# A four-layer decoder trunk on eight cores: modulation products with the conditioning vectors stationary, two weight tiles at a time, and a last projection with two sum banks

## The chip, the cores and the metric

The kernel runs on all eight cores of one Trainium2 chip. Each core works on one prompt sequence of 2048 positions and on 16 of the 128 sample rows; the weights are the same for all, and the cores do not talk to each other. The metric is the device time of the slowest core in microseconds (us).

## The reference, cut to what matters

Four layers run over the prompt and the sample rows:

```python
mod = silu(c) @ w_ada + b_ada                 # per sequence: shift, scale, gate
h = rmsnorm(x) * norm_g * (1 + scale) + shift
p = h @ w_in                                  # 12 parts of 512 or 1024 columns
y_a = a_b * conv3(a_c * a_h) * silu(a_g)
y_b = gelu(b_u) * spatial_gate(layernorm(gelu(b_v))) * silu(b_g)
y_c = pooled(c_x) @ pool_w ... * silu(c_g)
merged = sum(sigmoid(m_i) * (y_i @ w_branch[i]) for i in a, b, c)
x = x + gate * (merged @ w_out)
# after layer 4: y = rmsnorm(x) * final_g
```

The modulation `mod` is the small part that the change is about: per core only 17 conditioning vectors (one of the prompt, 16 of the samples) meet a weight of 1024 x 3072 in each layer. The products with `w_in`, `w_branch` and `w_out` are the large part. Outputs are the final x and some states.

## The kernel before

**Tiling.** x is held transposed, features on the 128 partitions in 8 chunks (`kc`), positions along the free axis. Each layer l is done in two halves: h = 0 is the positions 0 to 1023 in two sequence tiles of 512, h = 1 the rest in three, of 384, 384 and 272 columns (256 positions and the 16 sample rows). The loops are written for each engine by hand, and a planner (class `Plan`) walks the same steps once to number the semaphores, the sum banks, the temporary buffers and the weight slots.

**Order of one unit (l, h)** on TensorE (PE): the value projection; four convolution groups (m = 0 to 3), each with a weight tile of its own; the pooled branch; the products of the spatial gate with its two weight tiles; then the *merge loop*, and the output projection with two weight tiles. The merge loop runs over the column blocks j = 0 to 7, inside it over the sequence tiles ti, inside that over three branches br. A step (j, ti) is called unit step u and counted through: in h = 0 u = 2j + ti, in h = 1 u = 3j + ti. For each branch PE makes a gate product of eight matmuls (line 573) and a branch product of four (line 764).

**The weight ring.** Weights are streamed: 160 main tiles and 24 modulation tiles, each 128 x 4096 and 1 MB in the chip's memory as bf16, cast on the way from float32. They go into four slots. Every tile gets a number f in the order in which PE first uses it, and goes into slot f mod 4. GpSimd (POOL) issues the transfers in this order, each as soon as fill f - 4 has been used for the last time (`fill_end`, line 1472 and on; the issue is line 1476). In the merge loop the blocks of 128 x 128 lie in the order in which they are used: 36 blocks for each j (12 for each branch), 32 blocks in a tile. So the nine merge tiles (here 0 to 8; tile m holds the blocks 32m to 32m + 31) do not end where a column block ends, and each serves all the sequence tiles of its j.

**The modulation.** A layer has six modulation tiles of four chunks each: 0 and 1 for the shift, 2 and 3 for the scale, 4 and 5 for the gate. `ada(l, t)` (line 582) multiplies one: for each of four chunks eight matmuls with the weight block stationary and the 17 conditioning vectors moving, into one bank set aside for small sums (`side`). VectorE's `modulation` (line 1096) adds the bias. The first four blocks of layer 0 lie in the start; the others are put at places in the units (`ada_places`): "A" after the second convolution group, "C" after the pooled branch, "UG" ahead of the merge loop, "Mu" after unit step u. Before, each place has one tile; in the layers after 0, three places in each half.

**Sum banks.** PSUM has eight banks of 512 columns: seven in a ring for everything, and `side`.

**The end.** The last unit's output projection (line 809) goes over four sequence tiles (384, 272, 256 and 128 columns; `LAST_TILES`). For each of them the squares of x are summed by PE into `side` (line 798), ScalarE makes the factor out of the sum (`factor`, lines 987 and 989), and the final scaling is done by ScalarE and GpSimd for the first two tiles and half of the third, and by VectorE (line 1457) for the rest, after all of its additions. SyncE issues the outputs, that of the sample rows last.

Of the kernel before, what the change touches and what calls it, by code (L numbers as in the profile page):

```python
# [7 lines left out]
F32 = mybir.dt.float32  # L8
# [100 lines left out]
def on_gpsimd(t, kc):  # L109

    return t < 2 or (t == 2 and kc >= KC // 2)
# [7 lines left out]
class Plan:  # L119
# [4 lines left out]
    def __init__(self, nl):  # L124
        self.nl = nl
        self.total = {}
        self.at = {}
        self.taken = {ring: [] for ring in RINGS}
        self.place = {}
        self.freed = {}  # L130
        self.fill = {}
        self.fill_end = []
        self.steps()
# [69 lines left out]
    def ada(self, l, t):  # L203

        self.group("p_mod", (l, t), ("mod", l, t), (self.use("a", l, t),), ring="side")
        self.mark("mod", l, t)
# [32 lines left out]
    def unit(self, l, h):  # L239
# [121 lines left out]
        if (l, h) != (self.nl - 1, 1):  # L361
            for q in range(2):
                f = use("m", l, h, T_WO + q)
                for ti in range(len(tiles)):
                    for j in range(4 * q, 4 * q + 4):
                        group("p_wo", (l, h, j, ti), ("xw", l, h, j, ti), (f,))
                        mark("xw", l, h, j, ti)
            return
        for i, (t, j) in enumerate(LAST_ORDER):
            f = use("m", l, h, T_WO + j // 4)  # L370
            group("p_last", (t, j), ("x_last", t, j), (f,))
            mark("x_last", t, j)
            self.take("sq", "sq_last", (t, j), ("p_sq_last", t, j))
            mark("sq_last", t, j)
            if i >= LAST_LAG:
                self.last_sum(*LAST_ORDER[i - LAST_LAG])
        for t, j in LAST_ORDER[-LAST_LAG:]:
            self.last_sum(t, j)
        for t in range(len(LAST_TILES)):
            for kc in range(KC):  # L380
                if on_gpsimd(t, kc):
                    mark("xg", t, kc)
                mark("fg" if on_gpsimd(t, kc) else "fy", 1, t, kc)

    def last_sum(self, t, j):
        if j == 0:
            self.take("side", "p_ms_last", (t,), ("ln_last", t))
        self.mark("p_sq_last", t, j)
        if j == KC - 1:
            self.marks(("ln_last", "rstd_last"), t)  # L390


class Prog:
# [40 lines left out]
    def landed(self, *k):  # L434
        f = self.P.fill[k]
        return self.w_in[f % NSLOT], 16 * (f // NSLOT + 1)

# [55 lines left out]
    def alloc(self):  # L493
# [22 lines left out]
        self.scb = sb("scb", [128, KC, N1], BF16)  # L516
# [13 lines left out]
        self.hs = sb("hs", [128, KC, NS])  # L530
# [10 lines left out]
        self.slots = [sb("slot%d" % i, [128, 4096], BF16) for i in range(NSLOT)]  # L541
# [19 lines left out]
    def pe(self, e):  # L561
# [232 lines left out]
        def last_sum(t, j):  # L794
            n = LAST_TILES[t][1]
            bk = bank("p_ms_last", t, ring="side") if j == 0 else got("side", "p_ms_last", t)
# [21 lines left out]
    def act(self, e):  # L818
# [165 lines left out]
        def factor(t):  # L984
            c0, n, n_p = LAST_TILES[t]
            e.wait_ge(*at("p_sq_last", t, KC - 1))
            e.activation(out=self.nwb[:, 0:n], in_=got("side", "p_ms_last", t)[:, 0:n], func=AF.Ln, bias=self.epsc[:, 0:1], scale=1.0 / D).then_inc(S["ln_last"], 1)
# [4 lines left out]
        def scaled_by_gain(t, kc):  # L992
            if on_gpsimd(t, kc):
                c0, n, n_p = LAST_TILES[t]
                x = self.xT[:, kc, HALF + c0:HALF + c0 + n]
                e.wait_ge(*at("sq_last", t, kc))
                e.activation(out=x, in_=x, func=AF.Identity, bias=0.0, scale=self.col(O_FG + kc)).then_inc(S["xg"], 1)
# [3 lines left out]
        for i, (t, j) in enumerate(LAST_ORDER):  # L1001
# [6 lines left out]
            if t and j >= LAST_LAG - 1:  # L1008
                for kc in share(j - LAST_LAG + 1, KC - LAST_LAG + 1, KC):
                    scaled_by_gain(t - 1, kc)  # L1010
# [4 lines left out]
    def dve(self, e):  # L1015
# [55 lines left out]
        def scaled(l, h, ti, kc):  # L1071
# [6 lines left out]
            if n > n_p and kc == KC - 1:  # L1078
# [4 lines left out]
                e.tensor_tensor(out=self.hT[:, :, HALF:HW], in0=self.hs[:, :, :], in1=self.modT[:, l % 2, 0:8, 1:N1], op=ALU.add).then_inc(S["hs"], 1)  # L1083

# [5 lines left out]
        def modulation(l, t):  # L1090

            bk = got("side", "p_mod", l, t)[:, 0:4 * N1].rearrange("p (a b) -> p a b", a=4)
            o = self.modT[:, l % 2, 4 * t:4 * t + 4, :]
            e.wait_ge(*at("p_mod", l, t))
            if t < 4:
                e.tensor_tensor(out=o, in0=bk, in1=self.colsT[:, O_BA + l * 24 + 4 * t:O_BA + l * 24 + 4 * t + 4].unsqueeze(2).broadcast_to([128, 4, N1]),
                                op=ALU.add).then_inc(S["mod"], 1)
            else:
                e.scalar_tensor_tensor(out=o, in0=bk, scalar=0.5, in1=self.bah[:, l, 4 * t - 16:4 * t - 12].unsqueeze(2).broadcast_to([128, 4, N1]),
                                       op0=ALU.mult, op1=ALU.add).then_inc(S["mod"], 1)  # L1100
            if t == 3:
                ng = self.colsT[:, O_NG + l * 8:O_NG + (l + 1) * 8]
                e.wait_ge(*at("mod", l, t))
                e.scalar_tensor_tensor(out=self.gsP[:, :], in0=self.modT[:, l % 2, 8:16, 0], scalar=1.0, in1=ng, op0=ALU.add, op1=ALU.mult)
                step(e.scalar_tensor_tensor(out=self.gsS[:, :, :], in0=self.modT[:, l % 2, 8:16, 1:N1], scalar=1.0,
                                            in1=ng.unsqueeze(2).broadcast_to([128, 8, NS]), op0=ALU.add, op1=ALU.mult), "d_mod")


        cc, th = self.rings["tmp"][0][:, 0:KC * N1], self.rings["tmp"][1][:, 0:KC * N1]
        e.memset(self.ones[:, :], 1.0).then_inc(S["ones_set"], 1)  # L1110
        for sm in self.rings["small"]:
# [6 lines left out]
        e.tensor_scalar(out=self.scb[:, :, :].rearrange("p a b -> p (a b)"), in0=th, scalar1=0.5, scalar2=None, op0=ALU.mult).then_inc(S["scb"], 1)  # L1118
# [376 lines left out]
    def sp(self, e):  # L1495
# [49 lines left out]
        e.dma_start(out=d["ys"][:, :, :], in_=self.xT[:, :, SEQ:SEQ + NS]).then_inc(S["y_out"], 16)  # L1545
        e.wait_ge(S["y_out"], outs + 16)
# [11 lines left out]
def _build_streams(w_ada, w_in, w_branch, w_out):  # L1558
# [3 lines left out]
    for l in range(L):  # L1562
        a4 = w_ada[l].reshape(8, 128, 24, 128).transpose(0, 2, 1, 3)
        bl = [a4[kc, 4 * t + c] for t in range(NT_ADA) for kc in range(8) for c in range(4)]
# [98 lines left out]
```

## Time and profile before

| | before |
|---|---|
| runs shown (us) | 2690.8, 2774.7, 2369.9; median 2690.8 |
| profiled execution | 2369.9 us, span 2367.9 us on its slowest core (core 5) |
| spans of the eight cores | 2361.9 to 2367.9 us |
| granted TensorE clock, mean of a core | 0.994 to 0.999 |
| TensorE (PE) busy | 2322.1 us, 98% |
| VectorE (DVE) busy | 1624.6 us, 69% |
| ScalarE (ACT) busy | 857.5 us, 36% |
| GpSimd (POOL) busy | 117.9 us, 5% |
| weight transfers | 184 of 1 MB; 48% of the DMA engines' time |

Times in the rows are microseconds from the start of the span. A row of the timeline gives the start, the length, engine, line of the kernel, operation, output <- inputs, shape and count; in brackets the idle time ahead of it and what ended it. Rows of matmuls that follow each other overlap: the length has the way of the last result in it, so the time that PE spends on a group is the distance to the next row's start. The granted clock is a share of 2.4 GHz: 0.50 is 1.2 GHz.

### The profile page before, as it was taken

To read this page: it belongs to the slowest core of one execution; us is meant where nothing else is said; L and a number is where in the kernel's file an instruction comes from. 1 tells how busy PE (TensorE), PEld (TensorE's weight loads), DVE (VectorE), ACT (ScalarE), POOL (GpSimd) and SP (SyncE) were. 2 spreads that over 40 slices of the span, in tenths; PEclk is the share of its full clock that TensorE was granted. 3 is DMA by queue.
4 is the path that set the end of the run, shared out by engine and by line. 5 is a ranking of instruction groups with operands and counts; after the bars stand their busy time and mean duration, and the time that the engine had idled before them with its cause. 6 is when DMAs were issued, how large, how long until landed. Compare 5 with 4: busy or idle time off the path is not lost.

```text
span 2367.9 us, 44174 instructions; the slowest of 8 cores (2361.9 to 2367.9 us)
## 1 busy us (share of the span) xinstructions
PE 2322.1 (98%) x14324; PEld 1298.4 (55%) x14324; DVE 1624.6 (69%) x3296; ACT 857.5 (36%) x1606; POOL 117.9 (5%) x213
## 2 busy tenths in 40 slices
PE   5999999999999999999999999999999999999997
PEld 2444446666544445666654444566664444466665
DVE  4776676866767667776676667776676766768775
ACT  3433233433334323343233333343333433334334
POOL 0000000000000000000000000000000000000002
PEclk9999999999999999999999999999999999999999
DMA  9864555655455355564444546465453443545443
GB/s 182 149 148 84 99 111 97 98 92 90 90 90 90 72 94 96 84 111 89 83 79 88 91 74 121 71 91 99 90 90 72 73 73 71 106 77 74 79 94 115
DMA packets 54718, 223.50 MB, mean 94 GB/s; under 512 B 15008, under 2 KB 23072, under 8 KB 30944
## 3 DMA queue, kind: packets, MB, share of 16 engines
q0 software_dynamic: 27216, 194.52, 47.7%
q1 hardware_dynamic: 27280, 26.15, 3.8%
q8 instruction: 122, 2.00, 0.3%
q14 instruction: 100, 0.82, 0.1%
HBM read 405.14 MB, written 12.00 MB: 176 GB/s over the span
## 4 chain that ended last, share of the span: by engine, by line
PE 93%; DVE 3%; DMA 2%; issue 1%; ACT 1%; DVEq 0%; SPq 0%; ACTq 0%; POOLq 0%
PE bk L573 63%; PE bk L764 14%; PE bk L782 8%; PE bk L656 5%; DMA sb_xT<-xp 1%; PE bk L809 1%; PE side L582 1%; PE bk L598 1%; PE bk L727 1%; DMA sb_slot<-wa 0%; DVE sb_tmp L1142 0%; DVE sb_pm L1150 0%; DVE sb_xT L1165 0%; DVE sb_tmp L1043 0%; DVE sb_tmp L1372 0%
## 5 line engine op out<-in xcount | busy, mean ns | idle before, releaser
L573 PE MATMUL bk<-sb_hT,sb_slot 128*128 128x512 bf16 (+2 forms) x8960 | 1658.3, 338 | 2.7 <-DVE sb_tmp L1265 0.7
L573 PEld LDWEIGHTS bk<-sb_hT,sb_slot 128*128 128x128 bf16 x8960 | 872.5, 98 | 688.8 <-issue 8.5
L976 ACT ACTIVATE sb_tmp<-bk 128x512 f32<-128x512 f32 (+2 forms) x480 | 247.2, 515 | 696.0 <-PE bk L573 632.0
L1372 DVE SCALAR_TENSOR_TENSOR sb_tmp<-sb_tmp,bk 128x512 f32<-128x512 f32 (+2 forms) x480 | 277.6, 583 | 299.8 <-PE bk L764 259.7
L782 PE MATMUL bk<-sb_mg,sb_slot 128*128 128x512 bf16 (+2 forms) x1088 | 196.3, 343 | 0.0
L1476 POOL DMA_DIRECT2D sb_slot<-wm x160 | 85.3, 533 | 1928.2 <-PE bk L573 1430.2
L782 PEld LDWEIGHTS bk<-sb_mg,sb_slot 128*128 128x128 bf16 x1088 | 106.5, 98 | 88.7
L929 ACT ACTIVATE sb_tmp<-sb_zbuf,sb_colsT 128x512 f32<-128x512 f32 (+2 forms) x80 | 58.2, 728 | 234.0 <-DVE sb_zbuf L1256 234.0
L764 PE MATMUL bk<-sb_yC,sb_slot 128*128 128x384 bf16 (+2 forms) x640 | 137.8, 338 | 0.0
L764 PE MATMUL bk<-sb_yB,sb_slot 128*128 128x384 bf16 (+2 forms) x640 | 137.8, 338 | 0.0
L764 PE MATMUL bk<-sb_yA,sb_slot 128*128 128x384 bf16 (+2 forms) x640 | 137.8, 338 | 0.0
L842 ACT ACTIVATE sb_hT<-sb_tmp,sb_modT 128x384 bf16<-128x384 f32 (+2 forms) x144 | 87.3, 626 | 116.8 <-DVE sb_tmp L1076 116.8
L656 PE MATMUL bk<-sb_slot,sb_hT 128*128 128x512 bf16 (+1 forms) x544 | 120.2, 379 | 0.0
L1379 DVE TENSOR_TENSOR sb_mg<-sb_tmp,sb_tmp 128x512 bf16<-128x512 f32 (+2 forms) x160 | 94.3, 589 | 29.4 <-DVE sb_tmp L1372 29.4
L1379 DVE TENSOR_TENSOR sb_tmp<-sb_tmp,sb_tmp 128x512 f32<-128x512 f32 (+2 forms) x160 | 94.2, 589 | 17.4 <-DVE sb_tmp L1372 0.9
L1423 DVE SCALAR_TENSOR_TENSOR sb_xT<-bk,sb_modT,sb_xT 128x512 f32<-128x512 f32 (+2 forms) x136 | 88.8, 655 | 22.6 <-PE bk L782 21.9
L1260 DVE SCALAR_TENSOR_TENSOR sb_tmp<-sb_zbuf,sb_colsT,sb_tmp 128x512 f32<-128x512 f32 (+2 forms) x80 | 51.5, 644 | 61.6 <-ACT sb_tmp L929 61.4
L764 PEld LDWEIGHTS bk<-sb_yB,sb_slot 128*128 128x128 bf16 x640 | 62.6, 98 | 49.1
L764 PEld LDWEIGHTS bk<-sb_yC,sb_slot 128*128 128x128 bf16 x640 | 62.6, 98 | 49.1
L764 PEld LDWEIGHTS bk<-sb_yA,sb_slot 128*128 128x128 bf16 x640 | 62.6, 98 | 49.1
L656 PEld LDWEIGHTS bk<-sb_slot,sb_hT 128*128 128x128 bf16 (+1 forms) x544 | 52.6, 97 | 64.6 <-issue 2.1
L1076 DVE SCALAR_TENSOR_TENSOR sb_tmp<-sb_xT,sb_gsP,sb_rstd 128x384 f32<-128x384 f32 (+2 forms) x144 | 87.3, 625 | 0.0
(158 smaller groups left out, 1755.8 us busy)
## 6 DMA issues: line engine op xcount, KB each, us to landing
sb_slot<-wm POOLq DMA_DIRECT2D x160, 1024.0 KB, 9.0
sb_slot<-wa POOLq DMA_DIRECT2D x24, 1024.0 KB, 8.6
yp<-sb_xT SPq DMA_DIRECT2D x4, 1024.0 KB, 10.0
sb_xT<-xp SPq DMA_DIRECT2D x3, 1024.0 KB, 28.2
sb_xT<-xp SPq DMA_DIRECT2D x2, 1536.0 KB, 22.8
sb_xT<-xp SPq DMA_DIRECT2D x1, 2048.0 KB, 11.4
sb_lnv<-lnv SPq DMA_DIRECT2D x8, 256.0 KB, 10.1
yp<-sb_xT SPq DMA_DIRECT2D x4, 512.0 KB, 3.0
```

The costliest lines, as they stand in the source:

```text
L573: ins = e.matmul(bk, weights(kc), self.hT[:, kc, c0:c0 + wd], start=kc == 0, stop=kc == KC - 1)
L656: ins = e.matmul(bk[0:rows, :], self.hT[:, kc, c0:c0 + rows], w[:, kc * 512:(kc + 1) * 512], start=kc == 0, stop=kc == KC - 1)
L764: ins = e.matmul(bk[:, 0:n], block(base + 8 + k4), self.yb[br][:, k4, c0:c0 + n], start=k4 == 0, stop=k4 == 3)
L782: ins = e.matmul(bk[:, 0:n], w[:, b * 128:(b + 1) * 128], self.mg[:, kc, c0:c0 + n], start=kc == 0, stop=kc == KC - 1)
L842: e.activation(out=self.hT[:, kc, c0:c0 + n_p], in_=got("tmp", "hx", l, h, ti, kc)[:, 0:n_p], func=AF.Identity, bias=self.modT[:, l % 2, k ...
L929: e.activation(out=acc[:, 0:n_p], in_=self.zbuf[m % 2][:, 2 + c0:2 + c0 + n_p], func=AF.Identity, bias=cb, scale=w2).then_inc(S["a_cv"], 1)
L976: e.activation(out=gt[:, 0:n], in_=got("bank", "p_gt", *k)[:, 0:n], func=AF.Tanh, scale=0.5).then_inc(S["gt"], 1)
L1076: e.scalar_tensor_tensor(out=t[:, 0:n_p], in0=self.xT[:, kc, x0:x0 + n_p], scalar=self.gsP[:, kc:kc + 1], in1=self.rstd[:, c0:c0 + n_p], o ...
L1372: e.scalar_tensor_tensor(out=gt[:, 0:n], in0=gt[:, 0:n], scalar=1.0, in1=got("bank", "p_br", *k)[:, 0:n], op0=ALU.add, op1=ALU.mult).then_ ...
L1379: e.tensor_tensor(out=o, in0=acc[:, 0:n], in1=gt[:, 0:n], op=ALU.add).then_inc(S["mg"], 1)
L1423: e.scalar_tensor_tensor(out=self.xT[:, j, x0:x0 + n_p], in0=bk[:, 0:n_p], scalar=self.modT[:, l % 2, 16 + j, 0:1], in1=self.xT[:, j, x0:x ...
L1476: e.dma_start(out=self.slots[f % NSLOT][:, :], in_=src).then_inc(self.w_in[f % NSLOT], 16)
```

## The change

It changes three things.

1. *Modulation.* The conditioning vectors (padded from 17 to 32 columns, `scb`) become the stationary operand, in each of the four groups of 32 columns of the array, and the weights the moving one. A call takes one or two weight tiles; in a pair each matmul streams 2 x 128 columns from two slots. The host lays the blocks out so that column group q makes the features 32q to 32q + 31 of each chunk. The sums then lie with the vectors on the partitions, and VectorE transposes 32 x 32 blocks into `modr` ahead of the bias.
2. *Places.* The modulation tiles outside the start go in pairs, each pair at one place, and two tiles next to each other in the ring of four slots.
3. *The end.* Sums of the odd sequence tiles go into a bank of the ring, the last projection takes turns on the six others; VectorE's final scalings are partly put between its additions; ScalarE, VectorE and GpSimd share them in another way; the sample output is issued with the second tile.

```diff
 def ada_places(l, h, nl):
     if l == 0 and h == 0:
-        at = {"A": (0, 4), "M2": (0, 5), "M6": (1, 0), "M10": (1, 1)}
+        at = {"M3": (0, 4, 5), "M10": (1, 0, 1)}
     elif l == 0:
-        at = {"A": (1, 2), "C": (1, 3), "UG": (1, 4), "M6": (1, 5)}
+        at = {"A": (1, 2, 3), "M6": (1, 4, 5)}
+    elif h == 0:
+        at = {"M6": (l + 1, 0, 1)}
     else:
-        at = {"A": (l + 1, 3 * h), "C": (l + 1, 3 * h + 1), "M6": (l + 1, 3 * h + 2)}
+        at = {"A": (l + 1, 2, 3), "M6": (l + 1, 4, 5)}
...
-        def ada(l, t):
-            w = slot("a", l, t)
-            bk = bank("p_mod", l, t, ring="side")
-            e.wait_ge(*landed("a", l, t))
-            for c in range(4):
-                for kc in range(KC):
-                    ins = e.matmul(bk[:, c * N1:(c + 1) * N1], w[:, (kc * 4 + c) * 128:(kc * 4 + c + 1) * 128], self.scb[:, kc, :],
-                                   start=kc == 0, stop=kc == KC - 1)
+        def ada(l, *ts):
+            bk = bank("p_mod", l, ts[0], ring="side")
+            for t in ts:
+                e.wait_ge(*landed("a", l, t))
...
+            for kc in range(KC):
+                for q in range(4):
+                    c0 = (kc * 4 + q) * 128
+                    ins = e.matmul(bk[q * 32:(q + 1) * 32, 0:n * 128].rearrange("p (a b) -> p a b", a=n), self.scb[:, kc, :],
+                                   self.slab[:, at_slot[0]:at_slot[-1] + 1:pitch, c0:c0 + 128],
+                                   start=kc == 0, stop=kc == KC - 1, tile_position=(0, q * 32))
             ins.then_inc(S["p_mod"], 1)
...
+            e.wait_ge(*at("p_mod", l, ts[0]))
+            e.transpose(out=self.modr[:, 0:n * 128], in_=got("side", "p_mod", l, ts[0])[:, 0:n * 128]).then_inc(S["mod_t"], 1)
+            e.wait_ge(*at("mod_t", l, ts[0]))
...
+            e.wait_ge(*at("mod", l, ts[-1]))
...
                 e.tensor_tensor(out=self.hT[:, :, HALF:HW], in0=self.hs[:, :, :], in1=self.modT[:, l % 2, 0:8, 1:N1], op=ALU.add).then_inc(S["hs"], 1)
+                e.wait_ge(*at("hs", l))
...
 def on_gpsimd(t, kc):
-    return t < 2 or (t == 2 and kc >= KC // 2)
+    return t == 0 or (t < 3 and kc < KC // 2)
...
+def finals_behind(t, j):
+    if t == 2 and j >= KC // 2:
+        return [(1, j)]
+    if (t, j) == (3, KC - 1):
+        return [(2, kc) for kc in range(KC // 2, KC)]
+    return []
...
+    def take_last(self, kind, key, freed_by):
+        m = len(self.taken["last"])
+        n = self.base + 1 + m % 6
...
         for t, j in LAST_ORDER:
             last_add(t, j)
-        for t in range(len(LAST_TILES)):
-            for kc in range(KC):
-                if not on_gpsimd(t, kc):
-                    last_final(t, kc)
+            for t2, kc in finals_behind(t, j):
+                last_final(t2, kc)
+        c0, n, n_p = LAST_TILES[3]
+        x = self.xT[:, 0:KC // 2, HALF + c0:HALF + c0 + n]
...
+        e.tensor_tensor(out=x, in0=x, in1=self.rstd[:, c0:c0 + n].unsqueeze(1).broadcast_to([128, KC // 2, n]), op=ALU.mult).then_inc(S["fy"], 1)
+        for kc in range(KC // 2, KC):
+            last_final(3, kc)
```

## Rows read from the trace of the kernel before

**Rows 1.** The page: busy time of each engine, its share, its instructions.
```profile
PE 2322.1 (98%) x14324; PEld 1298.4 (55%) x14324; DVE 1624.6 (69%) x3296; ACT 857.5 (36%) x1606; POOL 117.9 (5%) x213
```

**Rows 2.** Waits of PE: waiter <- waited for: us in total, times, longest.
```profile
PE side L798 <- ACT sb_nwb L987: 2.8, 3, 1.2
...
PE side L582 <- DMA sb_slot<-wa: 1.1, 1, 1.1
```

**Rows 3.** Timeline of PE, layer 0, h = 1, merge loop j 1 to 4.
```profile
502.31 0.63 PE L764 MATMUL bk<-sb_yB,sb_slot 128*128 128x272 bf16 x4
...
508.62 0.96 PE L582 MATMUL side<-sb_scb,sb_slot 128*128 128x17 bf16 x32
509.44 1.46 PE L573 MATMUL bk<-sb_hT,sb_slot 128*128 128x384 bf16 x8
...
518.07 1.09 PE L573 MATMUL bk<-sb_hT,sb_slot 128*128 128x272 bf16 x8
...
521.41 1.46 PE L573 MATMUL bk<-sb_hT,sb_slot 128*128 128x384 bf16 x8
522.71 0.81 PE L764 MATMUL bk<-sb_yC,sb_slot 128*128 128x384 bf16 x4
...
533.47 0.63 PE L764 MATMUL bk<-sb_yC,sb_slot 128*128 128x272 bf16 x4
...
537.28 1.46 PE L573 MATMUL bk<-sb_hT,sb_slot 128*128 128x384 bf16 x8
```

**Rows 4.** Timeline of PE, layer 1, h = 0: the spatial gate's products.
```profile
728.13 1.08 PE L727 MATMUL bk<-sb_wsT,sb_vb 128*64 128x128 bf16 x32
```

**Rows 5.** Timeline of POOL: issues of weight transfers, layer 0 and layer 1.
```profile
223.95 0.53 POOL L1476 DMA_DIRECT2D sb_slot<-wa  x1 [13.45 <-PE bk L764]
...
503.01 0.53 POOL L1476 DMA_DIRECT2D sb_slot<-wm  x1 [15.56 <-PE bk L573]
...
518.77 0.53 POOL L1476 DMA_DIRECT2D sb_slot<-wm  x1 [14.70 <-PE bk L764]
534.18 1.05 POOL L1476 DMA_DIRECT2D sb_slot<-wm  x2 [14.88 <-PE bk L573]
...
818.29 0.53 POOL L1476 DMA_DIRECT2D sb_slot<-wm  x1 [14.96 <-PE bk L573]
833.99 1.06 POOL L1476 DMA_DIRECT2D sb_slot<-wm  x2 [15.18 <-PE bk L573]
```

**Rows 6.** Weight transfers to landing: all 184; those issued at 503.01 and 223.95.
```profile
DMA to landing us min/median/max: 8.1/8.8/29.9
...
sb_slot<-wm POOLq DMA_DIRECT2D x1, 1024.0 KB, 8.7
...
sb_slot<-wa POOLq DMA_DIRECT2D x1, 1024.0 KB, 10.7
```

**Rows 7.** Timeline of PE, layer 0, h = 0, after unit step 6.
```profile
234.82 0.96 PE L582 MATMUL side<-sb_scb,sb_slot 128*128 128x17 bf16 x32 [1.06 <-DMA sb_slot<-wa]
```

**Rows 8.** Timeline of PE, layer 1, h = 0, start of j = 5.
```profile
836.74 1.89 PE L573 MATMUL bk<-sb_hT,sb_slot 128*128 128x512 bf16 x8
...
839.33 1.89 PE L573 MATMUL bk<-sb_hT,sb_slot 128*128 128x512 bf16 x8
```

**Rows 9.** Windows, core 0: busy us (count) of PE PEld DVE ACT POOL, granted clock.
```profile
20.00:30.00 10.00, 2.31 (x6) 0.49 (x5) 3.00 (x5) 2.36 (x5) 0.00 (x0) 0.50 1.03 177
...
39.50:40.00 0.50, 0.50 (x3) 0.25 (x2) 0.50 (x2) 0.50 (x2) 0.00 (x0) 0.71 1.10 164
```

**Rows 10.** Timeline of PE, core 0, at the start.
```profile
34.43 6.25 PE L608 MATMUL bk<-sb_ones 128*128 128x512 bf16 x16
```

**Rows 11.** Timeline of DVE, copies out of sum banks in the start.
```profile
66.75 2.48 DVE L1178 COPY sb_rawg<-bk 128x512 f32<-128x512 f32 x4
```

**Rows 12.** Timeline of DVE and ACT at the end.
```profile
2356.49 5.73 DVE L1457 SCALAR_TENSOR_TENSOR sb_xT<-sb_xT,sb_colsT,sb_rstd 128x256 f32<-128x256 f32 x12
...
2358.31 0.31 ACT L989 ACTIVATE sb_rstd<-sb_nwb 128x128 f32<-128x128 f32 x1
```

More of the change, by code:

```diff
@@ L128, in __init__ @@
         self.taken = {ring: [] for ring in RINGS}
+        self.taken["last"] = []
         self.place = {}
@@ L201, in steps, with ada @@
                 self.unit(l, h)
-    def ada(self, l, t):
-        self.group("p_mod", (l, t), ("mod", l, t), (self.use("a", l, t),), ring="side")
-        self.mark("mod", l, t)
+    def ada(self, l, *ts):
+        self.group("p_mod", (l, ts[0]), ("mod_t", l, ts[0]), tuple(self.use("a", l, t) for t in ts), ring="side")
+        self.mark("mod_t", l, ts[0])
+        for t in ts:
+            self.mark("mod", l, t)
     def squares(self, l, h, ti, kcs):
@@ L368, in unit @@
             return
+        self.base = len(self.taken["bank"])
         for i, (t, j) in enumerate(LAST_ORDER):
             f = use("m", l, h, T_WO + j // 4)
-            group("p_last", (t, j), ("x_last", t, j), (f,))
+            self.take_last("p_last", (t, j), ("x_last", t, j))
+            mark("p_last", t, j)
+            self.fill_end[f] = ("p_last", t, j)
             mark("x_last", t, j)
@@ L380, in unit @@
             for kc in range(KC):
+                if on_gpsimd(t, kc) or (t == 3 and kc < KC // 2):
+                    mark("xg", t, kc)
                 if on_gpsimd(t, kc):
-                    mark("xg", t, kc)
-                mark("fg" if on_gpsimd(t, kc) else "fy", 1, t, kc)
+                    mark("fg", 1, t, kc)
+        for t, j in LAST_ORDER:
+            for t2, kc in finals_behind(t, j):
+                mark("fy", 1, t2, kc)
+        for kc in range(KC // 2 - 1, KC):
+            mark("fy", 1, 3, kc)
+    def take_last(self, kind, key, freed_by):
+        m = len(self.taken["last"])
+        n = self.base + 1 + m % 6
+        self.place[("bank", kind) + key] = n % RINGS["bank"]
+        self.freed[("bank", kind) + key] = self.taken["bank"][n - RINGS["bank"]] if m < 6 else self.taken["last"][m - 6]
+        self.taken["last"].append(freed_by)
     def last_sum(self, t, j):
-        if j == 0:
+        if j == 0 and t % 2 == 0:
             self.take("side", "p_ms_last", (t,), ("ln_last", t))
+        elif j == 0:
+            self.place[("bank", "p_ms_last", t)] = self.base % RINGS["bank"]
+            self.freed[("bank", "p_ms_last", t)] = ("ln_last", 1) if t == 3 else self.taken["bank"][self.base - RINGS["bank"]]
         self.mark("p_sq_last", t, j)
@@ L436, in landed, with held @@
         return self.w_in[f % NSLOT], 16 * (f // NSLOT + 1)
+    def held(self, l, ts):
+        return sorted((self.P.fill[("a", l, t)] % NSLOT, t) for t in ts)
     def col(self, off):
@@ L529, in alloc @@
         self.smp = sb("smp", [128, 2, NS])
[L530 removed]
+        self.hs = self.over("hs", [128, KC, NS], F32, "modr")
         self.xT = sb("xT", [128, KC, SEQ + NS])
@@ L795, in last_sum @@
             n = LAST_TILES[t][1]
-            bk = bank("p_ms_last", t, ring="side") if j == 0 else got("side", "p_ms_last", t)
+            ring = "bank" if t % 2 else "side"
+            bk = bank("p_ms_last", t, ring=ring) if j == 0 else got(ring, "p_ms_last", t)
             e.wait_ge(*at("sq_last", t, j))
@@ L1007, in act @@
                 factor(t - 1)
-            if t and j >= LAST_LAG - 1:
-                for kc in share(j - LAST_LAG + 1, KC - LAST_LAG + 1, KC):
-                    scaled_by_gain(t - 1, kc)
+            if j and on_gpsimd(t, j - 1):
+                scaled_by_gain(t, j - 1)
+            if j == KC - 1 and on_gpsimd(t, j):
+                scaled_by_gain(t, j)
+            if t == 3 and j in (4, 5):
+                scaled_by_gain(t, j - 4)
+        scaled_by_gain(3, 2)
+        scaled_by_gain(3, 3)
         factor(len(LAST_TILES) - 1)
```

69 lines of the change are left out of this document (41 added, 28 removed).

## The prediction

> **What bounds the kernel now.** I read the page first, then TensorE's waits, then single stretches in order of time. The page says that TensorE (PE) is busy for 98% of the span [rows 1]; outside the first 45 us its waits are small, the two that matter here being 2.8 us for ScalarE's logarithm at the end and 1.1 us, once, for a weight tile [rows 2]. So a PE microsecond added or removed between start and tail is a microsecond of the kernel, and every weight tile must land before PE asks for it. The cover for that is the ring of four slots: fill f is issued by GpSimd only when fill f-4 has been used up.
>
> The profiled execution took 2369.9 us (span 2367.9). That is the lowest of the three runs shown; their median, 2690.8, is 13.5% higher, from executions in which the chip ran slower. My sum and my range are for the profiled kind. A change under 2% (47 us) cannot be told from none here.
>
> **Part 1, the modulation products.** One block of 32 products takes PE from 508.62 to 509.44, 0.82 us [rows 3]; 24 of them are 19.7 us. They are replaced by 10 pairs and 4 singles. In a pair 32 products stream 256 columns each, to four column groups. No row has four groups; the nearest has two, 64 columns wide: 32 products of 128 columns in 1.08 us with the way of the last result, 34 ns each [rows 4], where 128 columns at 2.4 GHz are 53 ns: two groups do run side by side. With four side by side a pair is 8 x 107 ns = 0.85 us and a single 0.43; one after another, 3.4 and 1.7 us. I take 0.95 and 0.55, near the first end, since the two-group row overlaps nearly fully: 9.5 + 2.2 = 11.7 us, a gain of 8.0. The ends are a gain of 9.5 and a loss of 21.
>
> A product of 17 columns now takes 0.82 / 32 = 26 ns, well over its 7 ns of streaming. The Trainium skill, TensorEngine Tiling (Array Packing), section "Instruction Overhead", gives every product an overhead of some 60 cycles however narrow it is; the row agrees (62 cycles of 2.4 GHz). By that floor a single block could not go under 0.8 us, and an estimate from the page makes the gain 7.0 instead of 8.0. Whether products in different groups pay it one after another, no row shows; the sum keeps 8.0.
>
> **Part 2, two tiles in the ring at once.** Before, one modulation tile stood between main tiles. Now two do, next to each other, and the slots they free go to later fills, not to the next one. The next two main tiles each have only one main tile's worth of PE work as cover, less what the sequence tiles share. This I count event by event on the old clock, for the seven such places that lie in the merge loop. Merge tile m holds blocks 32m to 32m+31; for (column block j, sequence tile, branch b) the gate uses blocks 36j+12b to +7 and the branch product the next four.
>
> From PE's end of use to GpSimd's issue is 0.70 us (533.47 to 534.18). A transfer lands 8.1 us after issue at the least, 8.8 in the median; the one at 503.01 took 8.7, and one with another issued right behind it 10.7 [rows 5, 6]. PE starts 0.17 us after a landing (223.95 + 10.7 = 234.65, start 234.82) [rows 6, 7]. That place, layer 0 after unit 6, is the proof that this ring can stall PE.
>
> *Second half (h = 1), pair after unit 6, in layers 0, 1 and 2.* (a) The second modulation tile waits for merge tile 1 (gate of j=1, last tile, b=2, at 502.31), so is issued at 503.01 and usable at 511.88; PE asks at 508.62: 3.3 us. (b) Merge tile 4 waits for tile 2, whose end issued at 518.77; usable 527.64, asked for by the branch product of (3, 0, 1) at 522.71: 4.9. (c) Merge tile 5 waits for tile 3, released at 534.18, with two more fills right behind it: usable 545.05, asked for by the fifth product of the gate that starts at 537.28, so at 537.93: 7.1. Sum 15.3, times three 45.9 us [rows 3, 5, 6]. Each stall shifts all that follows, the releases too, so they add.
>
> *First half (h = 0), pair after unit 6, layers 1 and 2.* Tile 5 is now released at 818.29 and usable at 827.16. The gate of (5, 0, 1) starts at 839.33; that of (4, 0, 1) is six steps of 2.59 us (836.74 to 839.33) earlier, and its fifth product 0.86 later, 824.65: stall 2.5. Tile 6 is released at 833.99, two fills behind it, usable 844.86, asked for at 839.33: 5.5. Together 8.0, times two 16.1 us [rows 5, 8]. The second modulation tile itself has 10.4 us of cover for 9.6: no stall.
>
> *Layer 0, first half*, pairs after units 3 and 10. In steps of 2.59 us the distance from release to need is 6.9 us four times; twice alone (0.71 + 8.7 + 0.17 = 9.6) and twice followed (11.6): 2 x (2.7 + 4.7) = 14.8, less the 1.2 us that PE lost there before: 13.6.
>
> The pairs after the second convolution group in h = 1 stand between main tiles that no sequence tile shares: 96 products each, two thirds of them at 1.30 us for eight (521.41 to 522.71) [rows 3] and the rest a little shorter, so 13 us of cover or more for at most 11.6: nothing. Sum of part 2: 45.9 + 16.1 + 13.6 = 75.6 us. With 8.3 and 9.9 for the landings it is 65; with 13.3 for each that is followed, 93.
>
> **Part 3, the clock after a stall.** The old kernel never stalls PE for 3 us after the start, so this is bounded. On core 0 the granted clock reads 0.50 from 20 to 30 us, the lower level of 1.2 GHz, with PE sparsely used, and is back in the slice from 39.5, after dense products from 34.43 [rows 9, 10]: 5.3 us at half rate, 2.7 lost. Seventeen new stalls of 2.5 us or more; ten are over 4.5. The cost is between nothing and 46 us. No row decides, and I take half of what the ten would cost, 14 us.
>
> **Part 4, VectorE.** Each block adds a transpose from the sum bank, waits for it and ends with a wait. The nearest rows are copies of 128x512 out of a bank at 2.48 / 4 = 0.62 us [rows 11]; a transpose of 128 columns is four times narrower, so 0.2 to 0.6, and 0.5 with its two waits. In the merge loop that is hidden: PE runs ahead by seven banks, and at these places it stands still anyway. At the start it is not hidden: four singles lie in the chain from the first norm to the first full layer, 4 x 0.5 = 2.0 us (1 to 4). Queued behind the first is the scaling of x, and PE's first projection waits for that. The new wait after the sample rows' h is 0.2 us, four times, under PE's bank lead: nothing; without cover, 0.8.
>
> **Part 5, the tail.** VectorE's last twelve scalings run from 2356.49 to 2362.22 [rows 12], and SyncE issues the sample output after all of them. Afterwards four of the third tile, one wide one (0.6, as the copies of rows 11) and four narrow ones (under 0.48 each, the mean of the twelve) are left, held by the last rstd at 2358.6: the end is near 2360.7, 1.5 earlier. One issue less stands at SyncE's end: 1.0, an estimate. With two sum banks the 2.8 us of waits for the logarithm [rows 2] go; the projections share six banks instead of seven, so I credit half, 1.4. Together a gain of 4 (bounds 1 to 6).
>
> **Sum.** 2369.9 - 8.0 + 75.6 + 14 + 2 - 4 = 2449.5, taken as 2449 us, 3.3% slower.
>
> **Rivals.**
> 1. *The clock falls at each long stall.* Same ring stalls, but all ten stalls over 4.5 us cost 2.7: 27 instead of 14, 2462 us. For it: [rows 9]. Against: nothing of the middle of the trace shows a drop, but no stall there is long enough to say. Chance 0.22, inside my range. The Trainium skill, TensorE: Matmul & The Clock Gate, section "Why this matters for your kernels", warns that idle gaps between bursts of products bring back the half rate; by that rule it would be this rival, and the trace has no idle of that length in its middle to test it.
> 2. *The column groups run one after another.* Then part 1 costs 21 us instead of gaining 8: 2449 + 29 = 2478. Against: rows 4. Chance 0.07.
> 3. *Short stalls.* Landings of 8.3 and 9.9 and a clock that stays up: 2369.9 - 9 + 65 + 1 - 5 = 2422; with little contention between cores still less, down to 2410. Chance 0.13.
> 4. *The other side: the ring does not stall.* If transfers issued into a quiet queue landed fast enough, only the gains would be left: 2369.9 - 8 + 2 - 4 = 2360, no change. It decides at the distance from release to need less 0.9 us: 3.8 us at (b), 3.6 at (c), 5.2 to 6.0 in the first halves. Against it stand all 184 fills: none landed under 8.1 us [rows 6]. Chance 0.05.
> The forecast itself, half the clock cost, has 0.53.
>
> **How the numbers follow.** The range 2415 to 2488 runs from just under rival 3's sum to above rival 2, and takes in the landings' bounds; it leaves out rival 4, the low end of rival 3, and a clock cost over 27 with late landings, together under 0.2. Slower by over 2% means above 2417: forecast, rivals 1 and 2 and half of 3, 0.88; within 2%: the rest of 3 and most of 4, 0.10; faster by over 2%: what is left of 4, 0.02.
>
> **What the changed profile would show.** PE waits for weight DMAs of 60 to 95 us in all, about 17 of them, each right after one of the seven merge-loop pairs; with PE's busy share falling to about 95%. Blocks of the modulation at 0.9 to 1.0 us per pair. Granted clock under 0.98 in slices with pairs if part 3 holds. Little wait at the sum banks in the tail. Wrong would be: waits at a pair's own tile in h = 0, no wait for merge tiles 4 and 5, or pairs of over 2 us.

## The result, and the profile after

| | before | after |
|---|---|---|
| undisturbed executions, same chip (us) | 2368.8 and 2369.9 | 2440.7 to 2445.9, median 2444.7 |
| ratio | | 1.0314 [1.0301, 1.0327] |
| profiled execution, span (us) | 2369.9, 2367.9 | 2440.7, 2439.1 |
| spans of the eight cores (us) | 2361.9 to 2367.9 | 2419.1 to 2439.1 |

The kernel became 3.1% slower. The median of 2690.8 us shown for the old kernel comes from disturbed executions, which the comparison leaves out; against that number the same 2444.7 us would read as faster.

The page of the changed kernel, engines first, then the summary of the chain that ended last by engine:

```profile
PE 2340.5 (96%) x14004; PEld 1291.6 (53%) x14004; DVE 1631.3 (67%) x3312; ACT 856.9 (35%) x1606; POOL 115.1 (5%) x209
...
PE 83%; DMA 7%; DVE 6%; issue 2%; ACT 1%; DVEq 0%; SPq 0%; ACTq 0%; POOLq 0%
```

Against [rows 1] PE has 320 matmuls fewer and is yet 18.4 us longer busy. It does less and takes longer over it, so some of its work ran at a lower clock. The span grew by 71.2 us, so PE also stands still for 53 us more. Its waits on core 5 (waiter <- waited for: us in total, times, longest):

```profile
PE bk L612 <- DMA sb_slab<-wm: 34.1, 9, 6.2
PE side L635 <- ACT sb_sq L882: 23.4, 3, 13.8
PE bk L808 <- DMA sb_slab<-wm: 16.4, 5, 3.7
PE side L625 <- DMA sb_slab<-wa: 6.6, 3, 2.8
PE bk L612 <- DVE sb_hT L1226: 2.1, 1, 2.1
```

Three of these rows are waits for weights: 57.1 us in 17 waits, where [rows 2] had 1.1 us, once. After the start every one of the eight cores has 17 such waits, 48 to 57 us in all. Line 612 is the gate product, 808 the branch product, 625 the modulation. The row of line 635 is the wait for the first norm, which both kernels have. The wait at the sum bank in the tail, 2.8 us in [rows 2], is 0.5.

Where the 17 stand, in the merge loop of layer 0, h = 1 (timeline of PE, the place of [rows 3]):

```profile
524.67 1.06 PE L625 MATMUL side<-sb_slab,sb_scb 128*32 128x256 bf16 x32 [1.93 <-DMA sb_slab<-wa]
525.65 1.47 PE L612 MATMUL bk<-sb_hT,sb_slab 128*128 128x384 bf16 x8
...
542.82 1.44 PE L808 MATMUL bk<-sb_yC,sb_slab 128*128 128x384 bf16 x4 [3.72 <-DMA sb_slab<-wm]
544.05 2.76 PE L612 MATMUL bk<-sb_hT,sb_slab 128*128 128x384 bf16 x8
546.61 1.48 PE L808 MATMUL bk<-sb_yB,sb_slab 128*128 128x384 bf16 x4
...
567.15 1.44 PE L612 MATMUL bk<-sb_hT,sb_slab 128*128 128x384 bf16 x4 [6.20 <-DMA sb_slab<-wm]
```

Three stalls follow one pair: at the second modulation tile, at merge tile 4 in a branch product of y_C, at merge tile 5 in the fifth product of a gate. Each is where the prediction had counted it. The rows after the second stall also show the clock. Eight products of 384 columns take 2.76 us, against 1.46 in [rows 3]. The issues of GpSimd for the three:

```profile
516.96 0.53 POOL L1537 DMA_DIRECT2D sb_slab<-wa  x1 [15.56 <-PE bk L612]
535.00 0.53 POOL L1537 DMA_DIRECT2D sb_slab<-wm  x1 [17.51 <-PE bk L808]
...
557.04 1.59 POOL L1537 DMA_DIRECT2D sb_slab<-wm  x3 [20.99 <-PE bk L612]
```

and their times to landing, in this order (the last is the first of its three):

```profile
sb_slab<-wa POOLq DMA_DIRECT2D x1, 1024.0 KB, 7.6
...
sb_slab<-wm POOLq DMA_DIRECT2D x1, 1024.0 KB, 7.7
...
sb_slab<-wm POOLq DMA_DIRECT2D x1, 1024.0 KB, 10.0
```

GpSimd itself is idle for 15 to 21 us ahead of each issue, waiting for PE to give a slot back. So its queue is not what holds the tile up, nor is the sum of all bytes: over the whole kernel the queue of the weight transfers takes 45.5% of the DMA engines' time. The tile takes 7.6 to 10.0 us to land and is asked for too late. Those microseconds are not empty, though. While the one transfer issued at 535.00 is on its way and PE stands still, the DMA share (the last number but one) reads about 1:

```profile
538.82:539.82 1.00, 0.28 (x2) 0.00 (x0) 0.00 (x0) 0.49 (x1) 0.00 (x0) 1.00 0.98 205
539.82:540.82 1.00, 0.00 (x0) 0.00 (x0) 0.00 (x0) 0.00 (x0) 0.00 (x0) 1.00 1.02 213
```

A second transfer issued right behind shares these engines, which fits the longer landing of the third row (10.0 us) beside the first two (7.6 and 7.7).

The granted clock in windows of 5 us (PE, PEld, DVE, ACT, POOL busy; clock; DMA share; GB/s):

```profile
535.00:540.00 5.00, 4.10 (x28) 2.44 (x25) 1.97 (x5) 1.38 (x3) 1.05 (x2) 1.00 0.78 139
...
545.00:550.00 5.00, 5.00 (x22) 2.54 (x21) 1.67 (x3) 0.76 (x2) 0.00 (x0) 0.65 0.00 0
550.00:555.00 5.00, 5.00 (x35) 3.24 (x34) 2.22 (x4) 1.21 (x3) 0.00 (x0) 1.00 0.02 3
```

PE is busy for all of the second and third window, with 22 matmul records at a mean clock of 0.65 and 35 at 1.00: part of the former was run at 1.2 GHz. In slices of 1 us, PE's busy time times (1 - granted clock) adds up to 20.4 us after the start on core 5 (core 0 18.4, core 2 17.8, core 1 11.2), and to nothing in the old kernel. Stall by stall on core 5: the six stalls of 1.48 to 2.77 us are followed by no loss. Of the eleven of 3.14 to 6.20 us, ten are followed by 1.4 to 3.0 us of loss each; one, of 3.72 us, by none. The length of a stall does not decide alone: in the same execution one of 2.06 us (core 7, at 512.02) and one of 2.21 us (core 3, at 219.41) are followed by 1.7 and 1.6 us of loss, and one of 3.78 us (core 3, at 1740.08) by none. By core the loss after the start is 11 to 22 us.

**Where the 71.2 us come from.** Stalls 57.1 - 1.1, and 17 times the 0.16 us of the last result's way that a row's idle time leaves out: 58.7. Clock: 20.4. Pairs: 0.98 us from start to next start (524.67 to 525.65) for twice 0.82, ten times: -6.6. Start: -0.2; the merge loop begins 147.4 us after the last squares, against 146.1 before, of which 0.8 were a modulation block that now stands in the merge loop. That is 2.2 us later, but x had landed 2.4 us sooner in this execution. Tail, from the first product of the last projection to the end of the span: 42.1 us (2397.00 to 2439.1) for 47.4, -5.3. Sum 67.0. Some 4 us have no place.

### The profile page after: what moved, and what is told of

Read it like the earlier page. It is cut to its first block, busy times and chain, and to the rows that moved or that the text cites. A ratio compares the mean times of both kernels' runs of the same rounds, so it can differ in the third digit from the quotient of the medians.

```text
span 2439.1 us, 43552 instructions; the slowest of 8 cores (2419.1 to 2439.1 us)
## 1 busy us (share of the span) xinstructions
PE 2340.5 (96%) x14004; PEld 1291.6 (53%) x14004; DVE 1631.3 (67%) x3312; ACT 856.9 (35%) x1606; POOL 115.1 (5%) x209
## 3 DMA queue, kind: packets, MB, share of 16 engines
q0 software_dynamic: 27216, 194.52, 45.5%
## 4 chain that ended last, share of the span: by engine, by line
PE 83%; DMA 7%; DVE 6%; issue 2%; ACT 1%; DVEq 0%; SPq 0%; ACTq 0%; POOLq 0%
PE bk L612 55%; PE bk L808 12%; PE bk L826 8%; DMA sb_slab<-wm 5%; PE bk L700 4%; PE bk L854 1%; DVE sb_tmp L1198 1%; DMA sb_xT<-xp 1%; DMA sb_slab<-wa 1%; PE side L625 0%; PE bk L642 0%; PE bk L771 0%; ACT sb_tmp L974 0%; DVE sb_small L1271 0%; DVE sb_pm L1206 0%
## 5 line engine op out<-in xcount | busy, mean ns | idle before, releaser
L612 PE MATMUL bk<-sb_hT,sb_slab 128*128 128x512 bf16 (+2 forms) x8960 | 1673.6, 340 | 39.4 <-DMA sb_slab<-wm 34.1
L612 PEld LDWEIGHTS bk<-sb_hT,sb_slab 128*128 128x128 bf16 x8960 | 875.6, 98 | 741.9 <-issue 69.9
L826 PE MATMUL bk<-sb_mg,sb_slab 128*128 128x512 bf16 (+2 forms) x1088 | 196.3, 343 | 0.0
L1537 POOL DMA_DIRECT2D sb_slab<-wm x160 | 85.2, 534 | 1968.0 <-PE bk L612 1476.6
L808 PE MATMUL bk<-sb_yC,sb_slab 128*128 128x384 bf16 (+2 forms) x640 | 142.1, 346 | 14.9 <-DMA sb_slab<-wm 14.9
L826 PEld LDWEIGHTS bk<-sb_mg,sb_slab 128*128 128x128 bf16 x1088 | 106.4, 98 | 88.7
L808 PE MATMUL bk<-sb_yA,sb_slab 128*128 128x384 bf16 (+2 forms) x640 | 138.3, 339 | 1.5 <-DMA sb_slab<-wm 1.5
L808 PE MATMUL bk<-sb_yB,sb_slab 128*128 128x384 bf16 (+2 forms) x640 | 139.2, 340 | 0.0
L700 PE MATMUL bk<-sb_slab,sb_hT 128*128 128x512 bf16 (+1 forms) x544 | 120.2, 379 | 0.2 <-ACT sb_tmp L956 0.2
L808 PEld LDWEIGHTS bk<-sb_yC,sb_slab 128*128 128x128 bf16 x640 | 63.4, 100 | 67.6 <-issue 21.0
```

Of the source, the lines that this page charges most:

```text
L612: ins = e.matmul(bk, weights(kc), self.hT[:, kc, c0:c0 + wd], start=kc == 0, stop=kc == KC - 1)
L700: ins = e.matmul(bk[0:rows, :], self.hT[:, kc, c0:c0 + rows], w[:, kc * 512:(kc + 1) * 512], start=kc == 0, stop=kc == KC - 1)
L808: ins = e.matmul(bk[:, 0:n], block(base + 8 + k4), self.yb[br][:, k4, c0:c0 + n], start=k4 == 0, stop=k4 == 3)
L826: ins = e.matmul(bk[:, 0:n], w[:, b * 128:(b + 1) * 128], self.mg[:, kc, c0:c0 + n], start=kc == 0, stop=kc == KC - 1)
L1537: e.dma_start(out=self.slots[f % NSLOT][:, :], in_=src).then_inc(self.w_in[f % NSLOT], 16)
```

## The experiments

The theory: two modulation tiles side by side in the merge loop leave the fills behind them too little cover; the stalls and the clock behind them make the loss. The rivals: that the new form of the products costs more than its rows show, that the new end does, or that the clock has nothing to do with it. In the edits, "A" with a number m stands for the place after convolution group m (0 to 3), and "..." for lines left out. Three groups of kernels ran each on one chip beside the old kernel: e_singles, e_conv, e_form and e_tail (old kernel 2371.9 us); e_busy, e_h1split, e_h0moved and e_conv2 (2372.2); after_again, e_busy_again and e_best. Ratios are against the old kernel of the same group.

**e_singles**: the changed kernel with the modulation tiles back at the old places, one at a time.

```diff
-        at = {"M3": (0, 4, 5), "M10": (1, 0, 1)}
+        at = {"A": (0, 4), "M2": (0, 5), "M6": (1, 0), "M10": (1, 1)}
...
-        at = {"A": (l + 1, 2, 3), "M6": (l + 1, 4, 5)}
+        at = {"A": (l + 1, 3 * h), "C": (l + 1, 3 * h + 1), "M6": (l + 1, 3 * h + 2)}
```

> The changed kernel with the modulation tiles taken one at a time, at the places of the kernel before; the new product form, the transposes and the new end stay. Ring theory (the loss comes from two modulation tiles next to each other in the ring of four slots): no wait for weights over 2 us is left; 20 blocks save 0.82 - 0.48 us each (-6.8), the start costs 2.2, the end gives 5.3: about 2360 us, ratio 0.996. Rival, product form (column groups, transposes and their waits cost the time): most of the 3.1% stays, 2420 us or more. Rival, slower transfers in the changed layout of the blocks: waits of some us stay at single tiles too.

2369.1 us, 0.9983 [0.9957, 1.0009]; no wait for weights over 0.6 us after the start. The places make the loss, not the form or the end. The gain is 4 us, with an interval from a loss of 2 to a gain of 10, where 10 were expected; the next run looks at what the form gives back.

**e_form**: the old kernel, places and end, with the new form of the products alone (vectors stationary, four column groups, transpose).

> The kernel before with the new product form alone: one tile at a time, old places, old end. Ring theory: -6.8 for 20 blocks, +2.2 at the start, 2365 us, ratio 0.998. Rival, product form: slower than before, 2390 us or more. What it tells beside the run with single tiles: the difference of the two is the new end.

2375.5 us, 1.0006 [0.9979, 1.0033]. So the form is not what costs 3.1%. No gain shows, although a single tile takes 0.56 us from start to start instead of 0.82; the expected 0.998 is the very end of the interval, so the time alone can't rule it out. Two rows of PE's waits:

```profile
PE bk L580 <- DVE sb_mixed L1356: 2.5, 4, 1.1
PE bk L580 <- DVE sb_hT L1189: 2.3, 1, 2.3
```

The first is not in the old kernel, the second is 0.6 there. VectorE's transpose and waits lie ahead of the spatial gate's evacuations (place "C") and ahead of the first h, and both hold PE up: 2.5 and 1.7, together 4.2 us of the gain of 24 x 0.26 = 6.2 us, go back.

**e_tail**: the old kernel with the new end alone.

> The kernel before with the new end alone (two sum banks, six banks for the last projection, the new sharing of the last scalings, the sample output earlier). The traces of before and after differ by 5.3 us from the last projection's start to the end, 47.4 against 42.1: 2364.6 us, ratio 0.998. My forecast had 4 us. If the gain were owed to the later, less regular arrival of that stage, it would be under 2 us.

2365.9 us, 0.9965 [0.9937, 0.9994]: a gain of 8 us, between 1 and 15, in agreement with 5.3 by the rows.

**e_conv**: all ten pairs in the convolution groups, where each weight tile has a whole group of products as cover.

```diff
...
+    if h == 0:
+        at = {"A0": (l, 4, 5), "A2": (l + 1, 0, 1)}
     else:
-        at = {"A": (l + 1, 2, 3), "M6": (l + 1, 4, 5)}
+        at = {"A1": (l + 1, 2, 3)}
```

> The changed kernel with all ten pairs kept but moved into the convolution groups, where a main tile lasts 14 us and ends before the next begins: in the first half of a layer tiles 4 and 5 of the same layer after group 0 and tiles 0 and 1 of the next after group 2, in the second half tiles 2 and 3 after group 1. Ring theory: pairs as such cost nothing, only their place in the merge loop does; waits for weights under 2 us in all, 2369.9 + 2.2 - 7.4 - 5.3 - 1.2 = 2358 us, ratio 0.995. Rival (a pair costs wherever it stands, since three transfers run at once): 1 to 3 us at each of ten pairs, 2370 to 2390 us.

2372.3 us, 0.9987 [0.9959, 1.0015]: the loss is gone, the expected gain missed. On each core one wait is left, of 1.5 to 5.3 us (timeline of PE, slowest core):

```profile
143.65 16.23 PE L607 MATMUL bk<-sb_hT,sb_slab 128*128 128x512 bf16 x64 [5.31 <-DMA sb_slab<-wm]
```

The fill behind the pair after the third group of layer 0 is issued while the rest of x still comes in, and lands 19.3 us after its issue. The next experiment on places was made from this row.

**e_conv2**: the same, but no pair late in the groups of h = 0.

```diff
...
+    if h == 0:
+        at = {"A1": (l, 4, 5)}
     else:
-        at = {"A": (l + 1, 2, 3), "M6": (l + 1, 4, 5)}
+        at = {"A0": (l + 1, 0, 1), "A2": (l + 1, 2, 3)}
```

> All ten pairs in the convolution groups, but in layer 0's first half only one: tiles 4 and 5 after group 1 in the first halves, tiles 0 and 1 of the next layer after group 0 and 2 and 3 after group 2 in the second. The first such placing had one wait of 1.5 to 5.3 us left, in layer 0, where three weight transfers met the 6 MB of x for the second half (a landing after 19.3 us). Ring theory: that wait goes and nothing comes back, 2362 to 2366 us, ratio 0.996 to 0.998. Rival: two pairs in a second half, where a group's cover is the same 14 us, bring a wait of some us of their own at each of three places: 2370 or more.

2364.9 us, 0.9971 [0.996, 0.9983]. PE busy 98%, waits for weights 0.2 us in all. Same products, same number of transfers, same end as the changed kernel, and 3.3% less time than the changed kernel by the two ratios: the loss is the places alone. It is also 0.3% faster than the old kernel. But the old kernel with the new end alone (e_tail, 0.9965) is as fast within what was measured, so no run shows a gain that the pairs themselves bring.

**e_h1split** and **e_h0moved** undo one half of the merge-loop pairs each. e_h1split: in h = 1 the second pair becomes singles at "C" and after unit step 6; e_h0moved: in h = 0 the old single places in layer 0, the pair at "A" from layer 1 on.

```diff
 e_h1split
...
-        at = {"A": (l + 1, 2, 3), "M6": (l + 1, 4, 5)}
+        at = {"A": (l + 1, 2, 3), "C": (l + 1, 4), "M6": (l + 1, 5)}
 e_h0moved
-        at = {"M3": (0, 4, 5), "M10": (1, 0, 1)}
+        at = {"A": (0, 4), "M2": (0, 5), "M6": (1, 0), "M10": (1, 1)}
...
-        at = {"M6": (l + 1, 0, 1)}
+        at = {"A": (l + 1, 0, 1)}
```

> The changed kernel with only the three pairs in the merge loop of the second halves split into a single tile after the pooled branch and a single one after unit step 6; the four pairs of the first halves stay. Ring theory, event by event: each of the three places loses its three stalls, 12.6 us of idle time in the changed kernel's trace (1.9 to 2.8, 3.7 and 4.4 to 6.2), and its share of the clock's loss, some 4 us: 2444.7 - 3 x 17 = 2394 us; 8 waits for weights left, all in the first halves, about 25 us. Rival (a general slowing by pairs, not by the place): three tenths of the loss of 75 us, 2422 us.

2399.4 us, 1.0111 [1.0091, 1.0131]: 2.0 of the 3.1% gone, where 2394 us were expected. Its slowest core waits 22.0 us for weights, in eight waits, all in h = 0.

> The complement: the pairs in the merge loop of the second halves stay, those of the first halves go (layers 1 and 2: the pair after the second convolution group; layer 0: single tiles at the places of the kernel before). Ring theory: eight stalls go, 23.4 us of idle time in the changed kernel's trace, 1.2 us comes back in layer 0, and some 7 us of clock go: 2444.7 - 29 = 2416 us; 9 waits left. If stalls add, its gain and that of the split second halves sum to the whole loss of 75 to 80 us; if a stall in one place only moves to the next, the two gains sum to clearly less.

2422.4 us, 1.0217 [1.0198, 1.0235]: 1.0% gone, where 2416 us were expected. Its slowest core waits 42.8 us, in nine waits, all in h = 1. The two parts sum to 3.0 of 3.1%, each known to some 0.2%, so within that the stalls add: 2.0% from the three merge-loop pairs of h = 1, 1.0% from the four of h = 0.

**e_busy**: 169 filler products into banks that the next start clears, 36.5 us of them, ahead of 14 of the 17 places where PE would wait. They are additional work, in time that was idle.

```diff
+                filler = {3: 11, 4: 14, 7: 4, 8: 12} if (l, h) == (0, 0) else {4: 14, 5: 16} if h and l < nl - 1 else {5: 5, 6: 14} if l < nl - 1 else {}
...
+                            for _ in range(filler.get(t - T_MRG, 0)):
+                                e.matmul(bk[:, :].rearrange("p (a b) -> p a b", a=4), self.ones[:, :], self.ones[:, :].unsqueeze(1).broadcast_to([128, 4, 128]), start=True, stop=True)
```

> The changed kernel with TensorE kept busy in 14 of the 17 stalls (those of merge tiles): before the group that will stand still, 4 to 16 products of ones into the bank that the group then overwrites, 0.216 us each, less than the stall itself, so that the weights land no sooner and no later. Clock theory (part of the loss is the granted clock, which falls at the stalls): the 20 us that the slices of the changed kernel's core 5 show as lost to a granted clock under 1.00 are mostly given back, 2425 to 2432 us. Rival (only the waiting counts, the clock costs nothing): unchanged, 2442 to 2447 us. If the extra products cost time of their own: slower than 2445.

2436.4 us, 1.0279 [1.026, 1.0297]. More work and 8 us less, so the clock is a real part of the loss; but 12 to 20 us less were expected. It was run again beside the changed kernel on one chip:

> The changed kernel once more, unaltered, beside the next run on the same chip. It is here because the run with TensorE kept busy was compared with a changed kernel that had run elsewhere. If transfers land at the same speed in both, the ratio is 1.031 again, and the shortest landing in the trace is that of the next run. What is open: the busy run gave back 8 us where its slices showed 12 to 16 us less lost to the clock; its waits and extra products together were 2 to 6 us longer, with shortest landings of 7.8 to 7.9 us against 7.4 to 7.5.

> The kernel with extra products in 14 of the stalls, on the same chip as the changed kernel. Theory: the clock's part is what the slices show, 12 to 16 us on each core, and the missing 5 us were slower landings on the other chip: now 12 to 16 us faster than the changed kernel of this call, ratio to before 1.025. Rival: part of what the slower clock costs is lost again because the extra products lengthen the stalls (landings no slower than in the changed kernel beside it): 8 us again, ratio 1.028.

2446.6 us, 1.0323 [1.0302, 1.0343], and 2438.9 us, 1.0284 [1.0264, 1.0304]: again 8 us, the rival's outcome and not the theory's. The traces say where the rest stays. On cores 0 and 3, mean of the two: the loss by the clock's slices falls from 18.6 to 4.9 us in the first pair of kernels, from 22.0 to 5.7 in the second, 14 and 16 us; waits for weights and the filler's 36.5 us together rise from 52.8 to 59.3 and from 55.9 to 63.0, 7 us each time. 14 to 16 less 7 are the 8. The same place as above in e_busy (timeline of PE, core 3; line 800 is the filler):

```profile
535.11 3.19 PE L800 MATMUL bk<-sb_ones 128*128 128x512 bf16 x14
540.08 0.81 PE L818 MATMUL bk<-sb_yC,sb_slab 128*128 128x384 bf16 x4 [1.79 <-DMA sb_slab<-wm]
540.73 1.46 PE L612 MATMUL bk<-sb_hT,sb_slab 128*128 128x384 bf16 x8
...
558.10 0.81 PE L612 MATMUL bk<-sb_hT,sb_slab 128*128 128x384 bf16 x4
561.40 1.44 PE L612 MATMUL bk<-sb_hT,sb_slab 128*128 128x384 bf16 x4 [2.48 <-DMA sb_slab<-wm]
```

After the second stall the clock is up now: 1.46 us for eight products instead of 2.76. Its fill was issued at 531.17 and PE goes on 8.9 us later, in the changed kernel on the same core 7.7 us later (537.00 to 544.70). The landing of this transfer on core 3 is a microsecond longer:

```profile
sb_slab<-wm POOLq DMA_DIRECT2D x1, 1024.0 KB, 8.8
```

against 7.6 there without the filler. Over the cores 0, 3 and 5 the time from an issue to PE's going on is some 0.5 us longer with the filler (in the median 8.3 for 7.8 us where one transfer is issued alone), and over all eight cores the shortest landing is 7.6 to 7.9 us instead of 7.4 to 7.5. On core 0 another part stays: five of the 17 waits are gone from its trace, so there the filler was as long as the stall or longer. Why transfers land later with the filler is open. That PE is busy does not explain it alone: in e_conv, where PE is busy for 98% of the span, the shortest landing is 7.4 to 7.5 us on all eight cores, as in the changed kernel.

**e_best**: e_conv2, and the four single tiles of the start in the old form, without a transpose.

> The placing with all pairs in the convolution groups, and the four single blocks of the start back in the old form (17 columns moving, no transpose). The start, from the last square of the first norm to layer 0's merge loop, was 2.2 us longer with the new form. Theory: these come back, 2362 us, ratio 0.996 or less against 0.9971. Rival: the start is bound by its own transfers of x and VectorE's scans, so nothing moves, 0.997.

2363.6 us, 0.9971 [0.9929, 1.0012]: the same as e_conv2, within what was measured, and so the rival's outcome. The wait for the first h falls from 2.6 us to 0.8, but a single block has its old 32 products of 17 columns again.

## Where the prediction held, and which of its steps missed

The step that failed is the price of a landing in part 2, 8.7 us alone and 10.7 followed: it made the term of the stalls 75.6 us, and the runs showed 58.7. The second is part 3: the clock cost 20 us instead of 14, by stalls that the prediction had held to be too short. The mechanism, the ring without cover behind a pair, is what the runs showed. That the sum came within 9 us of the profiled execution (2449.5 for 2440.7) is in part luck, since these two errors run against each other; the start came out 2 us better, the tail 1 us better, the products 1 us worse, and 4 us of the loss have no place.

- **Ring stalls: right in place and number, a size too large.** 17 waits where 17 were counted, each at the tile named. 58.7 us instead of 75.6 (idle time per pair in h = 1: 1.9, 3.7, 6.2 us in layer 0 instead of 3.3, 4.9, 7.1; in h = 0, layer 1, 2.1 and 3.8 instead of 2.5 and 5.5; to compare with the prediction's, 0.16 us are to be added to each). The term at fault is the landing. I took 8.7 us for a transfer alone and 10.7 for one followed, from two of the 184 in [rows 6]; with 0.17 for PE's start that is 8.9 and 10.9 us from issue to PE's going on. Measured on core 5, these are 8.1 us in the mean of the ten alone and 9.5 of the seven with others right behind. Ten at 0.7 less and seven at 1.4 less are 17 us, and that is the whole difference. Even the row's least of 8.1 us was too high a lower end: of the ten alone, seven land in 7.5 to 7.7 us, the others in 8.3, 8.4 and 9.6. The bound I called the lower end, 65 us (by its own terms it is 66), was no bound.
- **The clock: right that it falls, wrong in when and how much.** The prediction had 2.7 us for half of ten stalls over 4.5 us: 14. It was 20 on core 5, from ten stalls, but of 3.1 us and more, at 1.4 to 3.0 each; rows of the old kernel had no such stall to read this from. The Trainium skill, TensorE: Matmul & The Clock Gate, section "Why this matters for your kernels", names the idle gap between bursts as what brings back the half rate; the trace agrees (0.65 behind the stall of 3.72 us that ended at 542.82, with 1.00 ahead of it), though not stall by stall: one of 2.06 us was followed by a loss, one of 3.78 us was not. Rival 1, which followed that rule with 27 us for the clock, is no nearer on this term than the forecast (27 and 14 for 20). In the sum the two errors run against each other: 17 us too much for the stalls, 6 too little for the clock. Taking most of it away gained only 8 us in the two busy runs, which had 7 us of longer waits and filler with them; they give no clean price for the clock.
- **The products: the rate was right, the saving wasn't free.** 0.98 us for a pair and 0.56 for a single, for 0.95 and 0.55. Rival 2, column groups one after another, is out. That the saving wasn't free is read from the waits in e_form. On a single block, 57.58 to 58.14 below, 32 products of 128 columns take 17.5 ns each:

```profile
57.58 0.63 PE L625 MATMUL side<-sb_slab,sb_scb 128*32 128x128 bf16 x32
58.14 7.08 PE L612 MATMUL bk<-sb_hT,sb_slab 128*128 128x512 bf16 x32
```

  That is 42 cycles of 2.4 GHz. The Trainium skill, TensorEngine Tiling (Array Packing), section "Instruction Overhead", has some 60 for every product, however narrow; the trace disagrees where products of four column groups follow each other, and the measurement decides.
- **VectorE: "hidden" was wrong at one place.** The start is 2.2 us longer for the 2.0 predicted, and a transpose of 128 columns takes 0.3 us (row below), where 0.2 to 0.6 was given:

```profile
34.10 0.32 DVE L1144 STREAM_TRANSPOSE sb_modr<-side 128x128 f32<-128x128 f32 x1 [9.62 <-PE side L625]
```

  With the old places the block at "C" holds PE up by 2.5 us in all (e_form, e_singles). The change moves it away, so the sum did not suffer, but the reason I gave (PE runs ahead by seven banks) does not hold there. In the changed kernel that row is 0.5 us.
- **Tail**: 5.3 us gained for the 4 predicted, inside the bounds of 1 to 6; the bank wait went almost fully, where half was credited.
- **Rival 4, no stalls**, needed landings of 3.6 to 6.0 us; none came under 7.4. **Rival 3** had the stalls nearer (65 us for 58.7) and the clock wrong (1 us).
- What was foretold of the changed profile: waits of 60 to 95 us (57.1, under it), PE at 95% (96%), pairs of 0.9 to 1.0 us (0.98), a clock under 0.98 in the windows with stalls (0.65).

## What to carry to other kernels

In a ring of few slots, count for every tile the time from the release of its slot to its first use and hold it against one landing; engine shares, queue load and the total of bytes say nothing of it. Two small tiles side by side leave two later fills one main tile's work as cover where single ones leave two, so put them where long unshared tiles follow: with the pairs in the merge loop this kernel was 3.1% slower than the old one, with the same pairs in the convolution groups 0.3% faster. A stall of PE can cost more than its length: behind ten of the 17 on core 5 the clock was at 1.2 GHz for a while, at 1.4 to 3.0 us each. And a landing is to be priced with a microsecond to either side: the shortest of a core lay between 7.4 and 9.3 us in these runs.

## What the runs showed of the hardware

- 32 products of 128 columns over four column groups: 0.56 us; of 256 columns (two slots in one operand): 0.98 us. At 2.4 GHz, one after another, 32 x 128 columns would be 1.71 us and 32 x 256 columns 3.41 us, so products in four column groups overlap by 3.0 and 3.5 times.
- On core 5 of the changed kernel, stalls of up to 2.8 us left the granted clock at 1.00 and ten of eleven of 3.1 us and more were followed by 1.2 GHz. Length alone does not decide: on other cores single stalls of 2.1 and 2.2 us were followed by it and one of 3.8 us was not, and in e_busy it was one of 2.5 us with filler ahead of it (561.40, 1.44 us for four products of 384 columns; the full-rate row has 0.81).
- The shortest landing of a 1 MB weight transfer is 7.4 to 7.5 us on all eight cores of the changed kernel, in both of its runs, and just so in e_conv, whose PE hardly stands still. In the other kernels it is 7.4 to 9.3 us, by core; what sets it is open. While one such transfer is on its way the DMA share reads about 1. Beside the load of x one took 19.3 us.
